# Token-tile router logits, three extra fp32 matmuls ahead of the expert blocks, and row work moved between stages

## The chip, the cores and the metric

The kernel runs on one core of a Trainium2 chip. The metric is the device time of one execution in microseconds, the median of several. A core has five engines that run their own instruction streams and wait for one another by semaphores: TensorE (matmuls and transposes), VectorE, ScalarE, GpSimd and SyncE (SP), which here only issues DMAs.

## What is computed

Two layers of a hybrid decoder over 1024 tokens of width 1024, in fp32, and a last RMSNorm:

```python
h = rms_norm(x, attn_norm[l])
q, k, v, g_out, gk_low, u, vg, x_in, b_gate, c_gate = jnp.split(h @ w_in[l], split_points, axis=-1)
mixed = jnp.concatenate([gla(q, k, v, g_out, gk_low), gmlp(u, vg), conv(x_in, b_gate, c_gate)], axis=-1)
x = x + mixed @ w_out[l]
h = rms_norm(x, ffn_norm[l])
x = x + hier_moe(h, ...)   # best of 4 groups, then the best 2 of its 8 experts; each: silu(h@w_gate) * (h@w_up) @ w_down
```

The mixture of experts sorts the 2048 (token, choice) pairs by expert into blocks of 128 rows, padded per expert. Every block gathers its rows, goes through one expert and scatters its result; the next stage adds the two results of a token with their weights.

## The kernel before

Each layer has three blocks of code with a barrier behind each: `mixer` (projections and the three mixers), `route` (the router, with the table that says which row stands in which block) and `experts`. `final` stands at the end. A token tile is 128 tokens; X[:, j, :] is tile j of 8, kept in SBUF throughout.

**mixer.** The 1024 tokens go in two halves of four tiles. A half runs the column groups gk_u, qk, v, g, vg, conv0, conv1, out0, out1, each in 8 chunks (one for 128 rows of the weight). SP loads a chunk into w_raw (4 buffers, line 345), ScalarE rounds it to w_hi (5 buffers, line 605), GpSimd makes w_lo = w_raw - w_hi (line 374), and TensorE multiplies in three products, hi x hi, hi x lo, lo x hi (line 586). ScalarE's stream is written out by hand: `high_to(half, name, k)` emits the roundings up to that chunk, and the reads of finished tiles (`tile_out`, line 643) stand between. GpSimd takes the low parts in order, with a few small operations between them: two powers that stand ahead of the low parts of conv0 chunk 4 (`hr`, line 396) and chunk 6 (`gr`, line 400), and `row_rstds` for the second half ahead of vg chunk 4. The attention steps of a half run while g and vg are multiplied; VectorE masks the scores (line 815), updates the state (824) and squares the heads (806, 807). At the start of the second layer the results of the experts are loaded (YT) and added to X (`add_experts`, line 146); the four tiles of the second half are loaded behind the first four weight chunks and added before VectorE's bias addition (line 775). ScalarE squares the second half's rows behind the v tiles of the first half.

**route.** ScalarE squares all eight row tiles (1101). TensorE transposes X tile by tile (1125); VectorE (1186) and ScalarE (1105) copy the transposes to XT. VectorE scales the router weights by the norm gain once the five small loads are there (1192). The logits are computed with the 36 weight columns as the stationary side and 512 tokens as the moving one (1132): 16 fp32 products, and an fp32 product shows as two passes in the trace. They come out as 36 x 512, are copied (1111) and transposed back to tokens (1147). The normed rows are made for the gather: VectorE scales five tiles (1197), ScalarE and GpSimd the other three (1108, 1090), and SP stores all eight to h_rows (1075). Then VectorE runs a chain of small operations, each waiting for the one before (lines 1200 to 1298): group, two experts, weights, ranks within an expert, and the table of slots. The table is a product of one-hot matrices in bf16: hot_b (1279), hot_v (1283 on VectorE for one half of the columns, 1092 on GpSimd for the other) and hot_p (1286) are made, and 16 matmuls (1167) sum them.

**experts.** 32 blocks, more or less, in a loop of pairs. GpSimd gathers the rows of a block (1397) and scatters its result (1422), TensorE transposes the rows (1585), multiplies by gate and up (1595 to 1597) and, after ScalarE's silu, by down (1624 to 1626). ScalarE and VectorE split every weight into hi and lo (1464, 1526); the down weights have one buffer, which is split for block b while block b is worked on. The first gather can only be issued once the block has begun.

## Time and profile before

| | us |
|---|---|
| median of 3 runs | 1652.49 (1650.72 to 1653.18) |
| the profiled execution, its own time | 1650.34 |
| its span, first to last instruction | 1648.5 |

| engine | busy us | share of the span |
|---|---|---|
| TensorE, matmuls | 1481.6 | 90% |
| VectorE | 1020.8 | 62% |
| ScalarE | 881.0 | 53% |
| GpSimd | 642.7 | 39% |

Layer 0: mixer from 0 to 412 us, route to 462, experts to 798. Layer 1: mixer to 1218, route to 1267, experts to 1604, and the last norm to the end. The mean granted clock of TensorE is 0.954 of full speed; 1.0 is 2.4 GHz, and 0.5 is 1.2 GHz. Busy shares are means over stretches with different limits, so they have to be read stage by stage. In a timeline row the numbers are start and length in us; square brackets at the end give how long the engine had stood idle before, and who released it. A row that ends in x4 stands for four instructions, and its length runs to the end of the last.

### The profile page before, as it was taken

How to read it: one execution, taken by the hardware profiler on the slowest of the kernel's cores; microseconds unless marked ns; L12 is line 12 of the kernel's file. 1: busy time of each engine (PE TensorE's matmuls, PEld its weight loads, DVE VectorE, ACT ScalarE, POOL GpSimd, SP SyncE). 2: the span in 40 equal slices, each digit the busy share in tenths (PEclk: the TensorE clock that was granted, in tenths of full speed). 3: DMA queues.
4: the chain of work that ended last, by engine and by line, in shares of the span. 5: the costliest groups of instructions: out<-in, count | busy, mean ns of one | idle time of the engine just before them, and what ended most of it. 6: DMA issues, size and time to landing. Idle time of an engine off the chain costs nothing. (4 is left out here: it accounts for less than half of the span.)

```text
span 1648.5 us, 23335 instructions
## 1 busy us (share of the span) xinstructions
PE 1481.6 (90%) x7558; PEld 1187.6 (72%) x7558; DVE 1020.8 (62%) x1444; ACT 881.0 (53%) x1395; POOL 642.7 (39%) x501
## 2 busy tenths in 40 slices
PE   7999999999669999999399999999993999999970
PEld 6877887777358887778387878878761788777750
DVE  2326321361879999999462442224448899999957
ACT  6623444331458788877363343523342788787842
POOL 5536345353323332222274544525522234322313
PEclk9999999999879999999699999999996999999985
DMA  6323233231579999997632232313335999999937
GB/s 210 84 51 93 69 91 90 55 87 58 200 271 354 379 380 373 359 371 272 243 112 68 63 107 73 98 53 76 104 110 187 340 361 364 367 374 378 371 132 307
DMA packets 139760, 335.31 MB, mean 203 GB/s; under 512 B 28176, under 2 KB 61232, under 8 KB 131504
## 3 DMA queue, kind: packets, MB, share of 16 engines
q1 hardware_dynamic: 118960, 294.56, 51.4%
q0 software_dynamic: 19008, 33.60, 5.5%
q10 hardware_dynamic: 1728, 6.29, 1.0%
q8 instruction: 40, 0.66, 0.2%
q14 instruction: 24, 0.20, 0.0%
HBM read 323.88 MB, written 46.14 MB: 224 GB/s over the span
## 5 line engine op out<-in xcount | busy, mean ns | idle before, releaser
L374 POOL TENSOR_TENSOR w_lo<-w_raw,w_hi 128x512 fp32r<-128x512 f32 (+3 forms) x288 | 354.4, 1247 | 389.8 <-ACT w_hi L605 389.8
L1526 DVE TENSOR_TENSOR gu_lo<-R_gu,gu_hi 128x1024 fp32r<-128x1024 f32 x256 | 298.5, 1218 | 18.8 <-ACT gu_hi L1464 18.8
L1464 ACT ACTIVATE gu_hi<-R_gu 128x1024 fp32r<-128x1024 f32 x256 | 253.4, 1054 | 79.6 <-DMA R_gu<-in_w_up_dram 44.0
L605 ACT ACTIVATE w_hi<-w_raw 128x512 fp32r<-128x512 f32 (+3 forms) x288 | 154.9, 559 | 198.7 <-PE bank L586 174.6
L1397 POOL DMA_INDIRECT XB<-h_rows,idx_in x68 | 108.3, 1592 | 286.7 <-PE bank L1585 260.2
L1595 PE MATMUL bank<-gu_hi,xT_hi 128*128 128x512 f32 x512 | 207.8, 406 | 12.1 <-DVE xT_lo L1532 11.8
L1597 PE MATMUL bank<-gu_hi,xT_lo 128*128 128x512 f32 x512 | 201.6, 394 | 0.0
L1596 PE MATMUL bank<-gu_lo,xT_hi 128*128 128x512 f32 x512 | 201.0, 393 | 0.0
L586 PE MATMUL bank<-w_hi,hT_hi 128*128 128x512 f32 (+2 forms) x512 | 179.2, 350 | 2.1 <-DVE hT_lo L752 1.0
L586 PE MATMUL bank<-w_hi,hT_lo 128*128 128x512 f32 (+2 forms) x512 | 173.0, 338 | 0.0
L586 PE MATMUL bank<-w_lo,hT_hi 128*128 128x512 f32 (+2 forms) x512 | 173.0, 338 | 0.0
L1422 POOL DMA_INDIRECT y_rows<-YB,idx_out x64 | 94.3, 1474 | 189.1 <-DVE YB L1573 176.3
L1526 DVE TENSOR_TENSOR dn_lo<-R_dn,dn_hi 128x1024 fp32r<-128x1024 f32 x128 | 151.4, 1224 | 8.7 <-ACT dn_hi L1464 8.4
L586 PE MATMUL bank<-hT_hi,w_hi 128*128 128x512 f32 x320 | 128.4, 401 | 0.2 <-POOL w_lo L374 0.2
L1464 ACT ACTIVATE dn_hi<-R_dn 128x1024 fp32r<-128x1024 f32 x128 | 128.5, 1059 | 0.0
L1595 PEld LDWEIGHTS bank<-gu_hi,xT_hi 128*128 128x128 f32 x512 | 97.0, 189 | 40.5 <-issue 18.4
L586 PE MATMUL bank<-hT_hi,w_lo 128*128 128x512 f32 x320 | 125.0, 391 | 0.0
L586 PE MATMUL bank<-hT_lo,w_hi 128*128 128x512 f32 x320 | 124.8, 390 | 0.0
L815 DVE COPY_PREDICATED PT<-causal,bank 128x256 f32<-128x256 int32 x32 | 12.5, 446 | 161.4 <-PE bank L471 161.4
L1624 PE MATMUL bank<-dn_hi,hbT_hi 128*128 128x512 f32 x256 | 106.7, 417 | 6.1 <-DVE dn_lo L1526 6.1
L1597 PEld LDWEIGHTS bank<-gu_hi,xT_lo 128*128 128x128 f32 x512 | 96.9, 189 | 21.1
L586 PEld LDWEIGHTS bank<-w_hi,hT_hi 128*128 128x128 f32 x512 | 96.5, 189 | 20.4 <-issue 5.5
(238 smaller groups left out, 2856.8 us busy)
## 6 DMA issues: line engine op xcount, KB each, us to landing
R_gu<-in_w_gate_dram SPq DMA_DIRECT2D x128, 512.0 KB, 6.4
R_gu<-in_w_up_dram SPq DMA_DIRECT2D x128, 512.0 KB, 14.6
R_dn<-in_w_down_dram SPq DMA_DIRECT2D x64, 1024.0 KB, 13.8
w_raw<-in_w_in_dram SPq DMA_DIRECT2D x96, 256.0 KB, 2.7
w_raw<-in_w_out_dram SPq DMA_DIRECT2D x64, 256.0 KB, 2.7
w_raw<-in_w_in_dram SPq DMA_DIRECT2D x64, 192.0 KB, 2.5
YT<-y_rows SPq DMA_DIRECT2D x20, 512.0 KB, 10.7
h_rows<-Hr SPq DMA_DIRECT2D x16, 512.0 KB, 2.8
```

The source lines that it names most:

```text
L374: g.tensor_tensor(w_lo[:, n % SPLIT, 0:ncols], raw, hi.bitcast(F32), ALU.subtract).then_inc(w_lo_ready, 1)
L586: ins = mm(dst, a, b, start=(kk == 0 and m == 0), stop=(kk == KT - 1 and m == 2))
L605: a(w_hi[:, n % SPLIT, 0:ncols], w_raw[:, n % RAW, 0:ncols], ACT.Copy).then_inc(w_hi_ready, 1)
L815: v.copy_predicated(out=PT[:].rearrange("p (a b) c -> p b a c", b=2)[:, b], mask=causal2, data=banks[6 + b][:, 0:2 * P].rearrange("p (a c) ...
L1397: g.indirect_dma_start(out=XB[s][:], out_offset=None, in_=h_dram[:, :], in_offset=bass.IndirectOffsetOnAxis(ap=idx_in[s][:, 0:1], axis=0), ...
L1422: g.indirect_dma_start(out=y_dram[:, :], out_offset=bass.IndirectOffsetOnAxis(ap=idx_out[s][:, 0:1], axis=0), in_=YB[s][:], in_offset=None ...
L1464: a(hi, raw, ACT.Copy).then_inc(unit_hi[u], 1)
L1526: v.tensor_tensor(lo, raw, hi.bitcast(F32), ALU.subtract).then_inc(unit_lo[u], 1)
L1595: mm(bk_gu[s][:], xT_hi[:, k, :], gu_hi[s][:, k, :], start=first, stop=False)
L1596: mm(bk_gu[s][:], xT_hi[:, k, :], gu_lo[s][:, k, :], start=False, stop=False)
L1597: ins = mm(bk_gu[s][:], xT_lo[:, k, :], gu_hi[s][:, k, :], start=False, stop=last)
L1624: mm(bk_y[o][:], hbT_hi[:, m, :], dn_hi[:, m, cols], start=first, stop=False)
```

## The change

Router:
- Each token tile's logits are computed as soon as its transposes are copied, with the 128 x 128 transposed tile as the stationary side and the 36 weight columns as the moving one: 64 fp32 products instead of 16. The copy of the logits and the transposes back go.
- XT is copied half by ScalarE, half by VectorE, for all tiles.
- Only the second half's rows are squared, scaled and stored here: scaled by ScalarE, multiplied by the gain on GpSimd, four tiles.
- The one-hot matrices are fp32, one hot_v with the row number (`row_no`) takes the place of two, and the table product has 51 columns instead of 102.

mixer:
- The first half's rows are squared (ScalarE, between the gk_u roundings of the second half), their norms taken (GpSimd, ahead of qk chunk 0), scaled (VectorE, into buffers not yet in use: Q, VG and O) and stored by SP between the loads of the second half's v chunks; ScalarE waits for the stores before it writes Q.
- The loads of the second half's X or YT tiles go out one by one behind the weight chunks 8, 10, 12 and 14.
- In layer 1 the additions to the second half's tiles stand in the attention steps of the first half.
- ScalarE's squares of the second half's tiles stand behind the vg tiles, with Z as their scratch; GpSimd takes their norms ahead of conv0 chunk 7, and VectorE's convolution waits for the squares.

experts:
- TensorE runs three fp32 matmuls, 128 x 128 by 128 x 512, into bank 7, which nothing else uses there, while the first rows are gathered.
- The down weights of the last block are split in the block before it, ahead of that block's y copy.

```diff
                         for half in range(HALVES):
+                            if half:
+                                for i in range(HT_):
+                                    high_to(half, "gk_u", 3 + i)
+                                    act.wait_ge(x_final, i + 1)
+                                    if i:
+                                        act.wait_ge(ffn_sumsq, i)
+                                    square_row(flat_of(VG), i, ffn_sumsq, ffn_ss)
                             high_to(half, "qk", 2)
...
-                            if half + 1 < HALVES:
-                                for i in range(HT_):
-                                    act.wait_ge(sumsq, (half + 1) * HT_ + i)
-                                    square(half + 1, i, VG[:].rearrange("p i c -> p (i c)"))
...
                             for i in range(HT_):
                                 tile_done(act, half, "vg", i)
                                 tile_out(half, VG[:, i, :], "vg", i, ACT.Gelu_apprx_tanh, slice(0, GM_W))
+                            if half + 1 < HALVES:
+                                for i in range(HT_):
+                                    act.wait_ge(sumsq, (half + 1) * HT_ + i)
+                                    square(half + 1, i, Z[:].rearrange("p f t -> p (f t)"))
...
-                            if (half, name, k) == (0, "vg", 4):
-                                row_rstds(pool, link, slice(HT_, NT), sumsq, rstd_ready)
+                            if (half, name, k) == (0, "conv0", 7):
+                                pool.wait_ge(sumsq, NT)
+                                row_rstds(link, slice(HT_, NT), rstd_ready)
+                            if (half, name, k) == (1, "qk", 0):
+                                pool.wait_ge(ffn_sumsq, HT_)
+                                row_rstds(link, slice(0, HT_), ffn_rstd_ready, ffn_ss, ffn_rstd)
...
+                            if half:
+                                dve.wait_ge(ffn_rstd_ready, HT_)
+                                dve.wait_ge(row_gain_loaded, 16)
+                                for i in range(HT_):
+                                    v.scalar_tensor_tensor(out=row_buf[i], in0=X[:, i, :], scalar=ffn_rstd[:, i:i + 1],
+                                                           in1=row_gain, op0=ALU.mult, op1=ALU.mult).then_inc(row_ready, 1)
...
+                                if L and half == 0:
+                                    add_experts(dve, link, YT[HT_ + i], HT_ + i, x_loaded[HT_ + i], added)
...
+                            dve.wait_ge(sumsq, HALVES * HT_)
...
-                                for j in range(HT_, NT):
-                                    load_rows(j)
+                            if n == NCHUNK:
+                                sp.wait_ge(um_tr, 2)
+                                sp.dma_start(row_gain, ffn_norm[bass.ds(L, 1), :].broadcast_to([P, D])
+                                             ).then_inc(row_gain_loaded, 16)
+                            i = n - NCHUNK - 2 * KT
+                            if 0 <= i < HT_:
+                                sp.wait_ge(row_ready, i + 1)
+                                sp.dma_start(h_dram[i * P:(i + 1) * P, :], row_buf[i]).then_inc(rows_stored, 16)
+                            late = n - 2 * RAW
+                            if late >= 0 and late % 2 == 0 and late // 2 < HT_:
+                                load_rows(HT_ + late // 2)
...
                         for j in range(NT):
-                            if j:
-                                act.wait_ge(sumsq, j)
-                            a(sq[:], X[:, j, :], ACT.Square, accum_out=ss[:, j:j + 1]).then_inc(sumsq, 1)
-                        for j in range(ON_DVE, NT):
+                            if j < HT_:
+                                if j:
+                                    act.wait_ge(sumsq, j)
+                                square_row(sq[:], HT_ + j, sumsq, ss)
                             act.wait_ge(x_tr, j + 1)
                             dst, src = xT_part(j, 0)
                             a(dst, src, ACT.Copy).then_inc(xT_act, 1)
...
+                        def logits_of(j):
+                            copied(pe, j)
+                            for k in range(KT):
+                                ins = mm(bk_log[:, j * NLOG:(j + 1) * NLOG], XT[:, k, j * P:(j + 1) * P], w_rg[:, k, :],
                                          start=(k == 0), stop=(k == KT - 1))
+                            ins.then_inc(logits, 1)
+
+                        for j in range(NT):
                             x_transpose(j)
+                            if j == 3:
+                                pe.wait_ge(w_ready, 1)
+                            if j >= 3:
+                                logits_of(j - 3)
+                        for j in range(NT - 3, NT):
+                            logits_of(j)
...
-                        dve.wait_ge(rstd_ready, 1)
-                        dve.wait_ge(gain_loaded, 16)
-                        for j in range(ROWS_DVE):
-                            v.scalar_tensor_tensor(out=Hr[:, j, :], in0=X[:, j, :], scalar=rs[:, j:j + 1],
-                                                   in1=gain[:], op0=ALU.mult, op1=ALU.mult).then_inc(row_dve, 1)
-                        dve.wait_ge(logits_tr, 1)
+                        dve.wait_ge(rstd_ready, HT_)
+                        dve.wait_ge(logits, NT)
...
+                        link(v.tensor_tensor(hot_b[:], iota_row[:, 0:NCOL].unsqueeze(1).broadcast_to([P, NQ, NCOL]),
+                                             high[:].unsqueeze(2).broadcast_to([P, NQ, NCOL]), ALU.is_equal))
+                        v.tensor_tensor(hot_v[:], hot_b[:], row_no[:].rearrange("p j k -> p (j k)").unsqueeze(2)
+                                        .broadcast_to([P, NQ, NCOL]), ALU.mult).then_inc(hot_v_ready, 1)
...
-                            for u in range(GU_UNITS, UNITS):
-                                high(u, s, i + 1, b + 1)
+                            if next_ahead:
+                                for u in range(GU_UNITS, UNITS):
+                                    high(u, s, i + 1, b + 1)
...
                             if next_ahead:
                                 silu(1 - s, b + 2)
+                            if next_ahead and not second_ahead:
+                                for u in range(GU_UNITS, UNITS):
+                                    high(u, 1 - s, i + 1, b + 2)
...
+                        for _ in range(WARM):
+                            ins = mm(bk_warm[:], ident[:], X[:, 0, 0:BANK], start=True, stop=True)
+                        ins.then_inc(warmed, 1)
                         x_transpose(0, 1)
```

## Rows read from the trace of the kernel before

**Rows 1.** Busy by stage: start:end, length; PE, PEld, DVE, ACT, POOL busy; clock, DMA, GB/s.
```profile
230.00:412.00 182.00, 178.97 (x950) 143.18 (x948) 61.78 (x91) 60.03 (x105) 81.74 (x63) 1.00 0.26 71
...
440.00:461.00 21.00, 3.42 (x27) 2.43 (x27) 17.99 (x58) 0.44 (x2) 1.55 (x1) 0.51 0.58 210
...
830.00:860.00 30.00, 29.81 (x144) 23.97 (x144) 22.22 (x13) 16.63 (x30) 24.61 (x13) 1.00 0.39 107
```

**Rows 2.** Timeline of the router's first part in layer 0: start, length, engine, line.
```profile
419.21 0.45 DVE L1192 TENSOR_TENSOR w_rg<-w_rt,ffn_gain_col 128x288 f32<-128x288 f32 x1
...
426.51 10.49 PE L1132 MATMUL bank<-XT,w_rg 128*36 128x512 f32 x24
...
427.23 12.37 DVE L1197 SCALAR_TENSOR_TENSOR Hr<-X,rs,ffn_gain 128x1024 f32<-128x1024 f32 x5
...
440.83 0.18 DVE L1206 TENSOR_TENSOR eq<-LG,m 128x32 f32<-128x32 f32 x1
```

**Rows 3.** The same timeline, SP's issue of the last bias load.
```profile
415.14 0.43 SPq L1064 DMA_DIRECT2D b_rt<-in_b_router_expert_dram  x1
```

**Rows 4.** DMA issues of that moment: KB each, us from issue to landing.
```profile
b_rt<-in_b_router_expert_dram SPq DMA_DIRECT2D x1, 16.0 KB, 4.0
```

**Rows 5.** Timeline of TensorE's weight loads for the transposes of the logits.
```profile
436.93 0.33 PEld L1147 LDWEIGHTS bank<-ident,LT 36*128 36x128 f32 x4 [0.83 <-issue]
```

**Rows 6.** Timeline of the start of the expert blocks in layer 0, TensorE.
```profile
467.39 1.97 PE L1585 MATMUL bank<-ident,XB 128*128 128x128 f32 x8 [7.84 <-DMA XB<-h_rows,idx_in]
...
470.77 0.79 PE L1595 MATMUL bank<-gu_hi,xT_hi 128*128 128x512 f32 x1 [1.41 <-DVE xT_lo L1532]
```

**Rows 7.** The router's row operations by line: ns min/median/max, first and last start.
```profile
L1090 POOL TENSOR_TENSOR Hr<-Hr,ffn_gain x6: 2356/3320/3323, 428.4 to 1239.2; 128x1024 f32<-128x1024 f32 x6
...
L1197 DVE SCALAR_TENSOR_TENSOR Hr<-X,rs,ffn_gain x10: 1271/3358/3419, 427.2 to 1243.6; 128x1024 f32<-128x1024 f32 x10
```

**Rows 8.** A copy of two columns in the mixer of layer 1, by tile.
```profile
L852 DVE COPY Hc<-halo x1: 973/973/973, 946.1 to 946.1; 128x2 f32<-128x2 f32 x1
```

**Rows 9.** Timeline of the router's table in layer 0.
```profile
453.49 1.01 DVE L1279 TENSOR_TENSOR hot_b<-iota_b,high 128x816 bf16<-128x816 bf16 x1
454.53 1.82 DVE L1283 TENSOR_SCALAR hot_v<-hot_b,tok 128x816 bf16<-128x816 bf16 x1
...
457.63 0.84 PE L1167 MATMUL bank<-hot_v,hot_p 128*128 128x102 bf16 x8 [7.31 <-DVE hot_p L1286]
...
459.58 0.21 DVE L1291 TENSOR_SCALAR hole<-bank 128x51 f32<-128x51 f32 x1 [0.96 <-PE bank L1167]
```

**Rows 10.** Busy by stage at the first expert products of layer 0, as in rows 1.
```profile
470.80:474.20 3.40, 3.40 (x8) 2.72 (x9) 3.38 (x6) 3.40 (x4) 1.39 (x1) 0.50 1.00 376
```

**Rows 11.** Timeline behind the vg tiles, first half of layer 1, ScalarE and GpSimd.
```profile
936.52 0.96 ACT L605 ACTIVATE w_hi<-w_raw 128x384 fp32r<-128x384 f32 x2
939.00 0.53 ACT L605 ACTIVATE w_hi<-w_raw 128x384 fp32r<-128x384 f32 x1 [1.52 <-PE bank L586]
...
938.43 2.52 POOL L374 TENSOR_TENSOR w_lo<-w_raw,w_hi 128x384 fp32r<-128x384 f32 x2
940.91 3.35 POOL L400 TENSOR_TENSOR gr<-gs,minus_half 128x16 f32<-128x16 f32 x1
944.23 5.77 POOL L374 TENSOR_TENSOR w_lo<-w_raw,w_hi 128x384 fp32r<-128x384 f32 x5
```

**Rows 12.** Timeline of ScalarE's squares in the router of layer 0, two of eight.
```profile
413.76 1.06 ACT L1101 ACTIVATE sq<-X 128x1024 f32<-128x1024 f32 x1
...
414.94 1.06 ACT L1101 ACTIVATE sq<-X 128x1024 f32<-128x1024 f32 x1
```

**Rows 13.** Timeline of VectorE in the attention steps of layer 1.
```profile
895.82 0.79 DVE L815 COPY_PREDICATED PT<-causal,bank 128x256 f32<-128x256 int32 x2 [8.03 <-PE bank L471]
```

**Rows 14.** Timeline of VectorE at the start of the second half of layer 1.
```profile
1043.23 1.54 DVE L775 TENSOR_SCALAR Z<-bank,gk_bias 128x512 f32<-128x512 f32 x2 [21.12 <-PE bank L450]
```

**Rows 15.** Timeline of TensorE in the last expert block of layer 0.
```profile
787.77 0.47 PE L1624 MATMUL bank<-dn_hi,hbT_hi 128*128 128x512 f32 x1 [3.03 <-DVE dn_lo L1526]
```

More of the change, by code:

```diff
@@ L763, in _ @@
                             hT_low(0, k, k)
-                        if L:
-                            for j in range(HT_, NT):
-                                add_experts(dve, link, YT[j], j, x_loaded[j], added)
                         dve.wait_ge(state_zero, 2)
@@ L909, in add_out @@
                                                     ).then_inc(bank_read[t % RING], 1)
+                                    if g == 1 and half + 1 < HALVES:
+                                        dve.wait_ge(bank_read[t % RING], t // RING + 2)
+                                        dve.sem_inc(x_final, 1)
                             if half + 1 < HALVES:
@@ L1105, in _ @@
                             a(dst, src, ACT.Copy).then_inc(xT_act, 1)
[L1106 to L1111 removed]
+                        act.wait_ge(rstd_ready, HT_)
+                        for i in range(HT_):
+                            j = HT_ + i
+                            a(Hr[:, i, :], X[:, j, :], ACT.Copy, scale=rs[:, j:j + 1]).then_inc(row_scaled, 1)
                         act.wait_ge(g_dif_ready, 1)
@@ L1559, in body @@
                                             ).then_inc(hbT_lo_ready, 1)
-                            for u in range(GU_UNITS, UNITS):
-                                low(u, s, b + 1)
+                            if next_ahead:
+                                for u in range(GU_UNITS, UNITS):
+                                    low(u, s, b + 1)
                             dve.wait_ge(yb_free[s], i + 1)
@@ L1569, in body @@
                                 hidden(1 - s, b + 2)
+                            if next_ahead and not second_ahead:
+                                for u in range(GU_UNITS, UNITS):
+                                    low(u, 1 - s, b + 2)
                             if second_ahead:
```

144 lines of the change are left out of this document (52 added, 92 removed).

## The prediction

> **What bounds the kernel now.** I read the busy time by stage first, then the order of time in the stages that the diff touches, and last the durations of single lines. In the long stretches of the projections TensorE sets the time: it is busy for 179 of 182 us in one of them, with ScalarE at 60 and GpSimd at 82 [rows 1]. There a removed instruction of ScalarE or GpSimd is worth nothing, but a chunk that comes late to TensorE costs its whole lateness. Between them lie stretches that belong to other engines: in the router's second part TensorE works 3.4 of 21 us and VectorE 18, with a clock of 0.51 [rows 1]. The router and the first expert block are the places where time can be won; the projections are where it can be lost. Everything below is per layer, told for the layer whose rows are shown; there are two.
>
> **Router, first part.** Before, VectorE scaled five of the eight row tiles from 427.23 for 12.37 us while GpSimd multiplied three others, and the first comparison of the routing chain stood at 440.83 [rows 2]. The change takes the five away and leaves GpSimd four. What is late next has three candidates.
> TensorE: the scaled router weights need the last bias load, issued at 415.14 [rows 3] and landed 4.0 us later [rows 4], so 419.1, and 0.45 us on VectorE: 419.6. (Before, six copies hid that wait, and the scaling stood at 419.21 [rows 2].) From there the order is written out: four logit tiles and four tiles of transposes until the eighth is transposed, and four logit tiles more. A logit tile is 8 fp32 products of two passes each, so 16 passes with 128 stationary and 36 moving columns. No row has that form. From below stands the return transpose with 36 moving columns, four loads in 0.33 us of which the last is 0.14: 0.063 us each [rows 5]; from above the transposes with 128 moving columns, eight in 1.97 us at the low clock of which the last is about 0.42 [rows 6]: 0.22 us, 0.11 at the high one. I take 0.072, near the first because its moving side is the same: 1.15 us a tile, bounds 1.0 and 1.7. With 0.9 us for a tile of transposes the eighth is done at 419.6 + 4 x 1.15 + 4 x 0.9 = 427.8 and the last logits at 432.7.
> GpSimd: it starts after ScalarE's copy and scaling of that tile (0.6 + 1.1 us and hand-over), 429.7. Its multiply takes 2.36 us at least, and up to 3.32 beside VectorE's; VectorE's own took 1.27 alone and 3.36 beside it [rows 7]. The two took turns. Even a copy of 2 columns took 0.97 us beside GpSimd's splits [rows 8]. The routing chain is mostly tensor-tensor operations in SBUF, so it gets about one of them in per multiply: four multiplies at 2.25 and 0.65 us of chain between them end at 439.4, and there the comparison goes on. Saved: 440.8 - 439.4 = 1.4 us, and 2.1 in the other layer, whose bias load lands 0.6 us sooner; 1.8 us on average (bounds -0.6 and 2.4 by the price of a pass).
> The page "SBUF — State Buffer" of the Trainium skill, section "SBUF: two separate sides", says that VectorE operations with two SBUF inputs and GpSimd operations that read SBUF exclude each other for whole instructions; the rows above agree, and the sum without that rule would be the first rival below.
>
> **Router, table.** Before, 6.1 us from the first comparison to the first use of the table (453.49 to 459.58), with 16 products in two groups of 0.84 us at the low clock [rows 9]. After, one fp32 multiply (1.0 us) stands where a multiply held up by GpSimd's took 1.82, so the first half is ready 0.8 us sooner; but the products are 32 fp32 passes, at the low clock. Bounds: 0.08 us a pass, as in the rows, and 0.22 as in [rows 6]. With 0.12 (twice 0.063): ready at 3.35, two groups of 1.9, hand-over 0.2: 7.35 instead of 6.1, less 0.25 for the dropped operation. Cost 1.0 us (bounds -0.3 and 4).
>
> **First expert block.** TensorE waits for the gathered rows until 467.39, transposes for 1.97 us and begins the products at 470.77 [rows 6]; until 474.2 they run at clock 0.50, eight in 3.4 us [rows 10], so 0.43 us apart, and at the high clock half of it. The three extra fp32 matmuls are six passes; a pass of 512 columns took 10.49/24 = 0.43 us at the high clock [rows 2], so 0.86 at the low one and 5.2 us in all: they end about when the rows land, so they delay nothing, and TensorE is then busy without a gap from 462.1 until the transposes end; before, the clock rose at 474.2, when it had worked without a gap since 470.77. So I expect the high clock at the first product. Saved: about 0.7 us on the transposes and 8 to 9 times 0.2, 1.6 to 2 us: 2.5 (bounds 1 and 3.3). VectorE's second slot of weights ends early enough (476.1, less what the transposes save) to pass it on.
>
> **Projections, the second half's squares.** They leave the place after the v tiles and go behind the vg tiles. There ScalarE splits the chunks conv0 4 and 5 at 936.52, right behind the vg tiles, and GpSimd, after a power operation, makes their low parts from 938.43, then a second power operation (940.91, 3.35 us), and conv0 6 from 944.23 [rows 11]. A conv0 chunk is nine products, so about 2.0 us of TensorE. The split of conv0 6 waited until 938.4 for the end of chunk conv0 1 [rows 11]; so TensorE needs conv0 4 at 942.5 and conv0 6 at 946.5. Four squares at 1.18 us each, start to start [rows 12], put the split at 941.2 and the low part at 941.8 to 943.2: 0.7 us late. The second low part ends at 944.9, the power at 948.1, conv0 6 at 949.1: 2.7 us late altogether. The norm of four tiles, now ahead of conv0 7 (1.3 us), brings 0.3 more. Nothing gives it back, since VectorE's convolution starts from the same TensorE tiles. Cost 3.0 us (bounds 0 and 4.6).
>
> **At nothing.** The second half's additions move among the attention steps of the first, where VectorE stood idle 8.03 us [rows 13]; two additions of the same size as the router's scalings take at most 3.4 us each beside GpSimd [rows 7]. TensorE was busy 29.8 of the 30 us in which they ran before [rows 1], so their old place gains nothing, nor do the loads that move with them (bounds: a gain of 1 us and a loss of 1). The first half's squares, powers and four scalings at the start of the second half end by 1039, VectorE is not needed before 1043.23 [rows 14]; SP passes the four stores between loads of v chunks. Without this cover each would cost up to 1 us. In the last block the weight split moves ahead of the y copy and of hbT: TensorE waited 3.03 us there until 787.77 [rows 15]; split, copy and hbT_lo now end at 787.7: 0, bounds -0.4 and 1.
>
> **Sum.** -1.8 + 1.0 - 2.5 + 3.0 = -0.3 us a layer, -0.6 for both. The profiled execution took 1650.3 us (span 1648.5), so 1649.7; the median of the runs is 2.2 above it: 1651.9.
>
> **Rivals.**
> Small operations slip past GpSimd: then the comparison follows the logits, at 434.0, 5.3 us sooner a layer: 1641.3. For it: the chain's operations are short. Against: the copy of 2 columns [rows 8]. 15%.
> The squares don't hold TensorE up, because the low parts come earlier than I count: 6 us less, 1645.9. For it: five stages of lead; against: the second power operation, which already leaves only 1.1 us. 17%.
> Slower: a pass with 128 fp32 stationary columns costs as much as one of the transposes, 0.11 us and 0.22 at the low clock [rows 6]. Place: 64 passes ahead of GpSimd's first multiply, 32 in the table. 64 x 0.038 + 32 x 0.10 = 5.6 us a layer: 1663. It turns the sum slower from about 0.09 us a pass. 16%.
> The page "TensorE: Matmul & The Clock Gate" of the Trainium skill, section "LDWEIGHTS (loading the stationary operand)", gives columns/1.2 ns whatever the rows, an estimate of 107 ns for 128 columns, which is this rival; the 36-row load of 128 columns at 0.063 us [rows 5] speaks against it.
> The short logit passes let TensorE's clock fall to its low level in the router's first part: tiles of 2.0 and 1.75 us, 6.8 us a layer: 1665.5. For it: the clock is low in all of the router's second part [rows 1]. 9%.
>
> **Numbers.** The forecast has 43%, with a range of its own of 1647 to 1657. About 0.2%, 3.3 us, is what a measurement of this kernel can tell from no change. The first two rivals and a fifth of the forecast are faster: 41%; the last two and a tenth of the forecast slower: 29%; the rest, 30%, is no difference. The range runs from 1641, which leaves out half of the first rival, to 1661, which leaves out the last and half of the third.
>
> **What would show it.** Right: GpSimd's four multiplies back to back with chain operations wedged between them; the comparison 1 to 2 us earlier in the stage; logit loads 0.06 to 0.08 us apart; the clock high when the first gate products start; a gap of TensorE ahead of conv0 6. Wrong: no such gap, chain operations of 0.2 us beside the multiplies, or a clock that falls again before the products.

## The result, and the profile after

The changed kernel takes 1688.61 us (median of 6 runs, 1676.83 to 1690.85), the kernel before 1652.47 (1650.72 to 1654.53): ratio 1.020, 95% interval 1.0172 to 1.0228. It is 36 us slower where I had forecast no change. Its runs lie in two groups: two at 1676.8 and 1679.9 with a mean granted clock of 0.946 and 0.945, four at 1687.6 to 1690.9 with 0.937 to 0.939. The profiled execution is the one of 1679.93 us.

The head of its page:
```profile
span 1678.1 us, 23819 instructions
PE 1515.1 (90%) x7778; PEld 1236.0 (74%) x7778; DVE 1002.5 (60%) x1428; ACT 884.6 (53%) x1401; POOL 638.2 (38%) x507
PEclk9999999999789999999699999999975999999985
```
TensorE is busy 1515 us where it was 1482, and the slices of low clock in the second layer are deeper. From the starts of instructions in the two timelines, layer by layer (us; "table" ends with the first use of the table):

| stretch | before, layers 0 / 1 | after | change | forecast |
|---|---|---|---|---|
| projections, to the router's first transposes | 412.6 / 405.5 | 414.7 / 408.0 | +2.1 / +2.5 | +3.0 |
| router, to the first rank product | 34.3 / 34.1 | 35.9 / 48.0 | +1.6 / +13.9 | -1.8 |
| table | 12.7 / 12.7 | 17.0 / 17.0 | +4.3 / +4.3 | +1.0 |
| to the second expert block's transposes | 18.5 / 18.5 | 15.9 / 15.7 | -2.5 / -2.9 | -2.5 |
| second to 32nd block | 294.2 / 295.0 | 297.0 / 296.3 | +2.7 / +1.3 | 0 |
| behind that | 40.3 / 70.2 | 40.0 / 72.5 | -0.2 / +2.3 | 0 |

The router's first part in layer 0, timeline, all engines (answers to [rows 2]):
```profile
414.70 5.35 PE L1149 MATMUL bank<-ident,X 128*128 128x128 f32 x32 [2.21 <-PEq L121]
...
422.00 0.46 DVE L1203 TENSOR_TENSOR w_rg<-w_rt,ffn_gain_col 128x288 f32<-128x288 f32 x1 [2.10 <-DMA b_rt<-in_b_router_expert_dram]
...
422.51 1.98 PE L1156 MATMUL bank<-w_rg,XT 128*128 128x36 f32 x16 [2.46 <-DVE w_rg L1203]
424.32 1.07 PE L1149 MATMUL bank<-ident,X 128*128 128x128 f32 x8
...
433.07 8.22 PE L1156 MATMUL bank<-w_rg,XT 128*128 128x36 f32 x64
...
435.05 9.51 POOL L1119 TENSOR_TENSOR Hr<-Hr,ffn_gain 128x1024 f32<-128x1024 f32 x4 [12.52 <-ACT Hr L1135]
...
442.61 1.99 DVE L1221 TENSOR_TENSOR hot<-LG,m 128x32 f32<-128x32 f32 x1
444.53 0.18 DVE L1213 TENSOR_TENSOR eq<-LG,m 128x32 f32<-128x32 f32 x1
```
Sixteen passes of a logit tile take 1.70 us (425.23 to 426.93 of the same timeline), 0.107 us each, and not 0.072. The bias load holds up the weights' scaling until 422.00, so the first pass stands 7.8 us after the stage's start, where I had 7.0. So the last tile of transposes ends 3 us later in the stage than I had it, and with it GpSimd's start (435.05). GpSimd's four multiplications run 2.38 us each; VectorE's subtraction on 32 elements a partition takes 1.99 us beside the last of them, and the comparison follows at 444.53. From GpSimd's start to the comparison I had 9.7 us, and 9.5 it is; but the comparison stands 29.8 us into the stage, 1.6 later than in the kernel before.

The same place in layer 1, TensorE:
```profile
1228.54 2.81 PE L1149 MATMUL bank<-ident,X 128*128 128x128 f32 x24 [2.06 <-PEq L121]
1231.94 1.06 PE L1149 MATMUL bank<-ident,X 128*128 128x128 f32 x8 [0.59 <-DVE XT L1200]
1235.16 3.63 PE L1156 MATMUL bank<-w_rg,XT 128*128 128x36 f32 x16 [2.16 <-DVE w_rg L1203]
1238.60 1.95 PE L1149 MATMUL bank<-ident,X 128*128 128x128 f32 x8
...
1255.38 13.71 PE L1156 MATMUL bank<-w_rg,XT 128*128 128x36 f32 x64
```
and the busy times of such stretches, columns as in [rows 1]:
```profile
414.70:435.10 20.40, 17.94 (x147) 17.70 (x148) 8.23 (x14) 10.03 (x18) 3.13 (x5) 0.92 0.52 189
...
1228.50:1247.80 19.30, 16.51 (x93) 16.09 (x93) 6.69 (x12) 7.49 (x14) 3.34 (x4) 0.65 0.59 200
1247.80:1276.60 28.80, 21.32 (x102) 21.18 (x103) 8.06 (x27) 7.07 (x9) 9.29 (x4) 0.50 0.19 74
```
Behind a wait of 2.16 us every pass takes twice as long: the clock is at 1.2 GHz, though TensorE works without a gap from 1235.16 on until the logits end. That is 12 us more than in layer 0, where the wait was longer (2.46 us) and the clock stayed high behind it.

The table in layer 0 and the start of its expert blocks (answers to [rows 9] and [rows 6]), the same timeline:
```profile
457.20 1.01 DVE L1286 TENSOR_TENSOR hot_b<-iota_row,high 128x816 f32<-128x816 f32 x1
458.24 1.01 DVE L1288 TENSOR_TENSOR hot_v<-hot_b,row_no 128x816 f32<-128x816 f32 x1
...
460.54 7.04 PE L1185 MATMUL bank<-hot_v,hot_p 128*128 128x51 f32 x32 [6.51 <-DVE hot_p L1292]
...
467.62 0.21 DVE L1297 TENSOR_SCALAR hole<-bank 128x51 f32<-128x51 f32 x1 [6.09 <-PE bank L1185]
...
469.85 4.48 PE L1615 MATMUL bank<-X,ident 128*128 128x512 f32 x6 [2.27 <-PEq L121]
...
475.35 1.16 PE L1598 MATMUL bank<-ident,XB 128*128 128x128 f32 x8 [1.02 <-DMA XB<-h_rows,idx_in]
...
477.92 0.50 PE L1608 MATMUL bank<-gu_hi,xT_hi 128*128 128x512 f32 x1 [1.41 <-DVE xT_lo L1541]
```
The 32 passes of the table take 7.04 us at the low clock, 0.22 each. The extra matmuls end a microsecond before the rows land; the transposes then take 1.16 us where they took 1.97, and the products start at the high clock.

The projections of layer 1, GpSimd and TensorE (answers to [rows 11]):
```profile
952.22 3.36 POOL L421 TENSOR_TENSOR gr<-gs,minus_half 128x16 f32<-128x16 f32 x1
...
955.55 0.99 POOL L390 TENSOR_TENSOR w_lo<-w_raw,w_hi 128x384 fp32r<-128x384 f32 x1
...
956.60 0.50 PE L607 MATMUL bank<-hT_hi,w_hi 128*128 128x512 f32 x1 [1.33 <-POOL w_lo L390]
```
The gap ahead of conv0 6 is there, with the second power in front of the low part. The last block of layer 0 (answers to [rows 15]):
```profile
796.19 0.50 PE L1640 MATMUL bank<-dn_hi,hbT_hi 128*128 128x512 f32 x1 [3.17 <-DVE hbT_lo L1566]
```
The other order of the last block moved its wait from one producer to the other, 3.03 to 3.17 us.

### The profile page after: what moved, and what is told of

The parts are those of the page before. It is cut to its first block and busy times, and to the rows that moved or that the text cites. A ratio compares the mean times of both kernels' runs of the same rounds, so it can differ in the third digit from the quotient of the medians.

```text
span 1678.1 us, 23819 instructions
## 1 busy us (share of the span) xinstructions
PE 1515.1 (90%) x7778; PEld 1236.0 (74%) x7778; DVE 1002.5 (60%) x1428; ACT 884.6 (53%) x1401; POOL 638.2 (38%) x507
## 5 line engine op out<-in xcount | busy, mean ns | idle before, releaser
L1608 PEld LDWEIGHTS bank<-gu_hi,xT_hi 128*128 128x128 f32 x512 | 96.0, 188 | 40.3 <-issue 18.8
L1609 PEld LDWEIGHTS bank<-gu_lo,xT_hi 128*128 128x128 f32 x512 | 96.2, 188 | 18.2
```

The lines of the kernel that those rows point to most:

```text
L1608: mm(bk_gu[s][:], xT_hi[:, k, :], gu_hi[s][:, k, :], start=first, stop=False)
L1609: mm(bk_gu[s][:], xT_hi[:, k, :], gu_lo[s][:, k, :], start=False, stop=False)
```

## The experiments

What I hold: three things cost (fp32 passes with 128 stationary columns, in the table and, by their place ahead of the last transposes, in the logits; a low clock behind TensorE's wait in the router; the squares in the projections), one thing pays (the extra matmuls). Times are medians, each with the kernel before of the same chip and hour beside it; ratios have 95% intervals.

### Is it the standing still that costs the clock?

```diff
 if j == 3:
+    for _ in range(3):
+        mm(bk_rank[:], ident[:], X[:, 0, 0:BANK], start=True, stop=True)
     pe.wait_ge(w_ready, 1)
```


> The changed kernel with three extra fp32 matmuls of 512 columns (into a bank that is free there, result unused) ahead of TensorE's wait for the scaled router weights: they fill the 2.2 to 2.5 us for which TensorE stood still, and save nothing by themselves. Theory A (TensorE's clock falls because TensorE stands still there): the granted clock stays high in the router's first part of both layers, the passes of the logits go 0.107 us apart in layer 1 too (they went 0.214), the comparison of layer 1 comes some 12 us sooner, the total goes from 1680 to about 1668, and the second group of runs at 1688 is gone. Rival B (the short passes themselves, or something else, let the clock fall): 1680 to 1690 as before this edit.

1665.93 us (1664.71 to 1669.45), before 1651.05; ratio 1.0089 (1.0067 to 1.011). No run is in either of the old groups. Layer 1, TensorE:
```profile
1233.56 2.74 PE L1164 MATMUL bank<-X,ident 128*128 128x512 f32 x6
1236.13 1.90 PE L1156 MATMUL bank<-w_rg,XT 128*128 128x36 f32 x16
...
1246.62 9.11 PE L1156 MATMUL bank<-w_rg,XT 128*128 128x36 f32 x64
```
The router's first part takes 35.8 and 35.3 us in the two layers, 12.7 less in layer 1. Matmuls without use, in a gap that they don't shorten, are worth 12 us against the faster group and 23 against the other: theory A for the 12 us. The edit does two things at once, though: TensorE no longer stands still, and what fills the gap are passes of 512 columns. And B has its part. The last 64 passes take 9.11 us, and 6.8 would be the high clock; the busy times there:
```profile
1248.00:1250.00 2.00, 2.00 (x21) 2.00 (x20) 0.00 (x0) 2.00 (x3) 1.41 (x1) 1.00 0.04 8
...
1252.00:1254.00 2.00, 2.00 (x11) 2.00 (x11) 0.00 (x0) 0.86 (x1) 2.00 (x2) 0.50 0.53 217
```
The clock falls in the midst of passes that follow each other without a gap, in layer 0 too (433.07 in the changed kernel: 8.22 us for 64). There it costs next to nothing, since GpSimd's multiplications end later still, at 444.56; in e7 below, which keeps the clock through all 64, the comparison follows GpSimd's last one just the same (445.36 behind 445.38).

```diff
-                                         ).then_inc(router_loaded, 16)
+                                         ).then_inc(bias_loaded, 16)
...
-                                dve.wait_ge(router_loaded, 80)
+                                dve.wait_ge(router_loaded, 48)
...
+                        dve.wait_ge(bias_loaded, 32)
```


> The changed kernel with the scaling of the router weights released by the weights' own loads; the two bias loads have a semaphore of their own, waited for where the bias is added. Theory A (standing still costs the clock): TensorE's gap shrinks from 2.46 to about 0.4 us, the clock stays high in both layers, each layer gains these 2 us as well: about 1664. Rival B (the passes cost the clock): only the 2 us a layer, 1676 or more, with 0.214 us a pass in layer 1.

Four runs: 1662.1, 1662.5, 1674.6, 1674.9 (before 1651.05; ratio 1.0101, 1.0061 to 1.0141). The profile is one of the slower. The last logits of layer 0, and the start of layer 1's:
```profile
431.29 10.72 PE L1157 MATMUL bank<-w_rg,XT 128*128 128x36 f32 x64
...
1232.06 2.54 PE L1157 MATMUL bank<-w_rg,XT 128*128 128x36 f32 x16 [0.40 <-DVE w_rg L1204]
1234.41 1.95 PE L1150 MATMUL bank<-ident,X 128*128 128x128 f32 x8
```
Neither theory as written: the gap shrank to 0.40 us in both layers, layer 0 (33.6 us) kept its clock until about 3 us into the last 64 passes, which take 10.72 us where 6.8 would be the high clock, and layer 1 lost it (45.2 us) a part of the way through the first tile. So doing away with most of the standing still is not enough: behind 0.40 us the clock still fell early in some executions. With the gap filled, none of four runs shows such a loss.

The other half of the question is whether the gap alone is enough:
```diff
 for j in range(NT - 1):
     x_transpose(j)
+    if j == 3:
+        pe.wait_ge(w_ready, 1)
-pe.wait_ge(w_ready, 1)
```


> The kernel before with one wait moved: TensorE waits for the scaled router weights behind the fourth tile's transposes, as the changed kernel does, and not behind the seventh's; the logits keep their old form (36 stationary columns, 512 moving). It stands still for some 2 us there and has nothing else changed. Theory A (standing still there is enough to lose the clock): the clock is low in the router's first part in some runs, 10 us a layer on top: 1660 to 1675, in two groups. Theory B (it takes the standing still and the short passes behind it together): the clock stays high, and the gap costs at most its 2 us a layer: 1651 to 1656.

1655.08 us in 10 runs (1653.23 to 1658.68), before 1652.78; ratio 1.0017 (1.0008 to 1.0026). Layer 0, where the clock did fall:
```profile
419.30 5.38 PE L1125 MATMUL bank<-ident,X 128*128 128x128 f32 x24 [1.66 <-DVE w_rg L1193]
424.62 3.91 PE L1132 MATMUL bank<-XT,w_rg 128*36 128x512 f32 x8
```
The 24 transposes ran at the low clock (2.8 us at the high one), and the long passes behind them at the high one after the first: granted 0.50 from 418.5 to 425.1 and 1.00 behind it. In layer 1, behind the same 1.66 us, the clock stayed high. The time is theory B's; the clock did fall, which B had excluded. A gap can start the fall in either form of the logits. In this form it ended within 7 us; with the 36-column passes of the changed kernel it did not end for 34 us.

It doesn't take 512-column passes to end it. The kernel before has a short fall at the very start of the stage, behind 2.11 us of standing still, and nothing but transposes runs until it is over (columns as in [rows 1]):
```profile
413.10:416.30 3.20, 3.20 (x17) 3.20 (x16) 2.96 (x8) 3.10 (x7) 1.31 (x2) 0.50 0.47 50
416.50:420.00 3.50, 3.29 (x28) 2.70 (x27) 3.50 (x7) 3.40 (x7) 0.00 (x0) 1.00 0.28 107
```

### The price of a pass, and the logits' form

```diff
-w_rg = local("w_rg", [P, KT, NLOG])
+w_rg = local("w_rg", [P, KT, 2 * NLOG])   # the weights twice; 72 columns moved
```


> The changed kernel with the three extra matmuls of e1_fill, and the router weights standing twice side by side, so that each logit pass moves 72 columns in place of 36; the second copy's results are not read. Two scalings of the weights and one more multiplication on VectorE cost about 1 us a layer. Theory A (a pass takes as long as its 128 stationary columns take to load): passes still 0.107 us apart, 1666 plus 2. Rival B (the moving columns and a fixed cost set it): passes 0.15 us apart or more, 5 us a layer on top.

1666.45 us (one run), before 1652.75. Layer 0:
```profile
423.36 2.00 PE L1156 MATMUL bank<-w_rg,XT 128*128 128x72 f32 x16
...
433.91 7.26 PE L1156 MATMUL bank<-w_rg,XT 128*128 128x72 f32 x64
```
The next tiles of 16 take 1.74 us up to what follows them, 0.109 us a pass with 72 moving columns against 0.107 with 36. Twice the moving work changes next to nothing, so the moving side does not set the pace: theory A. The section "LDWEIGHTS (loading the stationary operand)" of the page "TensorE: Matmul & The Clock Gate" of the Trainium skill puts the load of 128 columns at an estimate of 107 ns. The trace agrees at the high clock, with 0.107 us a pass; at the low clock it shows 0.214. The 36-row load of [rows 5], at 0.063 us, is no measure for these passes; why it is shorter, no run shows. Something that no theory named: the last 64 passes take 7.26 us in either layer, so in this one run the clock stayed high to the end of the logits, where e1 lost it.

The form of before, in the changed kernel: LT, its two copies, the eight small transposes and half-sized calls of `logits_of(h, ks)` come back, the rest stays.
```diff
-mm(bk_log[:, j*NLOG:(j+1)*NLOG], XT[:, k, j*P:(j+1)*P], w_rg[:, k, :], ...)
+mm(bk_log[h][0:NLOG, :], w_rg[:, k, :], XT[:, k, h*BANK:(h+1)*BANK], ...)
```


> The changed kernel with the logits formed as before: router weights stationary (36 columns), 512 tokens moving, copied back and transposed. Theory (passes with 128 stationary columns, and the wait and the clock that go with their place, make the router's first part long): TensorE works without a gap at the high clock, and four multiplications on GpSimd in place of VectorE's five scalings leave the comparison 1.4 us sooner after the stage's start than in the kernel before; 1680 falls to about 1661. Rival (GpSimd's multiplications, not the logits, hold up the routing chain): no better than 1664 in the first layer, that is the comparison no sooner than in the changed kernel.

1658.7 us (1654.4 to 1661.44), before 1651.05; ratio 1.0039 (1.0015 to 1.0063). VectorE in layer 0:
```profile
440.68 0.46 DVE L1218 TENSOR_TENSOR LG<-bank,ffn_rstd 128x288 f32<-128x288 f32 x1 [10.92 <-PE bank L1176]
...
441.99 0.18 DVE L1224 TENSOR_TENSOR eq<-LG,m 128x32 f32<-128x32 f32 x1
```
The comparison stands 27.0 us after the stage's first transposes and 26.1 in layer 1; the kernel before has 28.2 [rows 2] and 28.0. So the lighter row work is worth 1.2 and 2.0 us, my size, as long as the logits keep their old form. TensorE is what VectorE now waits for, and GpSimd ended at 440.1, before it.

This edit changes the order too. The old form takes 32 passes of 512 columns, 3.62 + 10.49 = 14.1 us [rows 2 has the longer part]; the 128 short passes take 13.7 us at the high clock. So at the high clock the form alone costs TensorE nothing. What differs is where the passes stand: here seven tiles of transposes come first and the eighth behind 8 of the long passes, and GpSimd starts 15.9 us into the stage (430.85), where it is 20.4 in the changed kernel. A kernel with the short passes in that order was not run, so the share of the order and that of the form are not told apart.

### The table

One-hot tiles in bf16, token and row block as two values, the second made by GpSimd, 16 matmuls of 102 columns: all as before.
```diff
-hot_v = local("hot_v", [P, NQ, NCOL])
+hot_v = local("hot_v", [P, NQ, 2, NCOL], BF16)
```


> The changed kernel with the table of before: one-hot tiles in bf16, two values a pair (token and row block), GpSimd making the second. If the 32 fp32 passes of 0.22 us at the low clock are the cost of the table, it is 4.3 us a layer cheaper: 8.7 us less than the changed kernel, so 1671 where that had 1680. If the cost lay in VectorE's comparisons on fp32 instead of bf16, it would be the same 4 us but shown by VectorE's rows; if the time is hidden, no change.

1677.1 us (1671.99 to 1684.94), before 1651.05; ratio 1.0157 (1.0119 to 1.0195). The two groups of the changed kernel are there again, their means some 6 us lower (1672 and 1683.5, against 1678.4 and 1689.4), where two tables make 8.7. This profile has the low clock in both layers:
```profile
423.11 3.40 PE L1161 MATMUL bank<-w_rg,XT 128*128 128x36 f32 x16 [2.30 <-DVE w_rg L1210]
...
475.03 0.84 PE L1190 MATMUL bank<-hot_v,hot_p 128*128 128x102 bf16 x8 [7.32 <-DVE hot_p L1300]
```
The router's first part takes 48.8 us in layer 0 (35.9 in the changed kernel's profile): this is the second group. The table is back at 12.7 us, 4.33 less, although hot_v takes VectorE 1.82 us here and 1.01 in the changed kernel. The passes were the price: 32 in fp32 at 0.22 us, where 16 in bf16 take 0.84 us for eight.

### The projections

On the kernel before, one move: squares behind the vg tiles, power ahead of conv0 7, VectorE waits for them.
```diff
-        square(half + 1, i, VG...)      # behind the v tiles
+        square(half + 1, i, Z...)       # behind the vg tiles
-if (half, name, k) == (0, "vg", 4):
+if (half, name, k) == (0, "conv0", 7):
```


> The kernel before with one move: the second half's four squares go from behind the v tiles to behind the vg tiles (scratch Z in place of VG), GpSimd's power for them from ahead of vg 4 to ahead of conv0 7, and VectorE waits for the squares ahead of its convolution. Theory A (the squares hold up the splits of conv0 4 and 5, these the release of two weight buffers, and GpSimd's second power then stands ahead of the low part of conv0 6): TensorE waits 1.3 us ahead of conv0 6 and loses 2.4 us in each layer: 1651 goes to 1656. Rival B (the loads and additions moved into the attention steps are the cause): no gap, 1651.

1658.74 us (1657.43 to 1659.34), before 1652.75; ratio 1.003 (1.0018 to 1.0042), 3.0 to 6.9 us. GpSimd and TensorE in layer 1:
```profile
947.81 3.36 POOL L400 TENSOR_TENSOR gr<-gs,minus_half 128x16 f32<-128x16 f32 x1
951.14 0.99 POOL L374 TENSOR_TENSOR w_lo<-w_raw,w_hi 128x384 fp32r<-128x384 f32 x1
...
952.18 0.50 PE L586 MATMUL bank<-hT_hi,w_hi 128*128 128x512 f32 x1 [1.31 <-POOL w_lo L374]
```
The same gap, by this move alone: theory A. The router's first transposes come 2.4 and 2.6 us later in the two layers than in the kernel before, all of what the changed kernel shows (2.1 and 2.5).

### The extra matmuls

On the kernel before, `for _ in range(3): mm(banks[7][:], ident[:], X[:, 0, 0:BANK], start=True, stop=True)` ahead of the first block's transposes, nothing else.

> The kernel before with the three extra fp32 matmuls ahead of the expert blocks and nothing else. Theory A (the stage is bound by its weight transfers, whose chain starts with VectorE's and ScalarE's splits, not with TensorE): the second block's transposes come 2.4 us sooner in each layer, as in the changed kernel, the lead is gone by the last blocks, and the total is the kernel before's 1651, within 1 us. Rival B (TensorE's start sets the stage, as I forecast): 2.4 us a layer less, 1646.

1647.28 us (1643.9 to 1650.49), before 1652.75; ratio 0.9965 (0.9953 to 0.9978), 3.6 to 7.8 us less. My theory A, taken from single profiles (the changed kernel's lead of 2.5 us over the kernel before is gone by the last block in layer 0), fell; my forecast, as rival B, stood. What misled me is scatter. Measured from the first use of the table, and against the profile of before, the 32nd block starts 0.55 us sooner on average in the 22 layers with the extra matmuls and 1.6 us later in the 10 without (all profiles up to e14, the kernel before itself among the 10): the lead of 2 us reaches the end, and one profile lies up to 3 us off.

### Put together

The changed kernel with logits, table and the second half's loads, additions, squares and powers as before:

> The changed kernel with its three costly parts undone: logits with 36 stationary columns as in e4_logits_36, the table in bf16 as in e3_table_bf16, and the second half's loads, additions, squares and powers back in their old places. What stays: the first half's rows scaled and stored by the mixer, four multiplications on GpSimd in place of five scalings on VectorE, the extra matmuls, the last block's order. Theory A (e4 showed the comparison 1.2 and 2.0 us sooner after the stage's start than before): 3.2 us less than the kernel before, 1648 beside its 1651, since these two microseconds lie ahead of the weight transfers' start. Rival B (the lead is given back in the expert blocks too): 1651, no difference.

1648.17 us (1644.13 to 1648.78), before 1652.75; ratio 0.9959 (0.9945 to 0.9973). Faster than both kernels, but no better than e5 shows for the extra matmuls alone. So the same without them (`WARM = 0`):

> e8_best without the three extra matmuls ahead of the expert blocks. e5 put those at 5.5 us of e8's 4.6 to 6.8, so one of the two savings of e8 seems lost. Theory A (the router's saving of 1.2 to 2.1 us a layer, which the trace of e8 shows, reaches the end): 3 us less than the kernel before, 0.998 of it. Theory B (it is given back in the expert blocks, and all of e8's gain is the extra matmuls'): no difference from the kernel before.

1652.83 us in 12 runs (1650.15 to 1656.7), before 1652.78; ratio 1.0001 (0.9992 to 1.0009). Theory B: the router's saving does not reach the end. In this profile layer 1 has it (32.0 us against 34.1) and layer 0 not (35.0 against 34.3), where TensorE waited 2.25 us for a copy of XT and the clock fell for the first logit passes:
```profile
422.57 1.06 PE L1158 MATMUL bank<-ident,X 128*128 128x128 f32 x8 [2.25 <-DVE XT L1217]
423.56 5.29 PE L1165 MATMUL bank<-XT,w_rg 128*36 128x512 f32 x8
```
e8's profile has 3.62 us in place of 5.29, and so have those of e11 and e14 below; e13's has the wait (2.00 us) and 5.32. That is two of these five profiles, in one layer each, and too few to explain the whole loss; it is one candidate, not shown.

Another was the place of the weight buffers: the two tiles that the change adds shift them by 64 bytes.

> The kernel before with an unused tile of 64 bytes a partition ahead of the weight buffers, so that these start at byte 66240 of the partition as in the changed kernel, and not at 66176. Theory A (the place of the buffers slows the transfers of weights): some 4 us more, 1657 beside 1653, lost from about the 13th block of each layer on. Theory B (something else in the changed kernels): no difference.

1653.91 us in 12 runs, before 1653.13; ratio 1.0001 (0.9992 to 1.0009). Theory B.

The last block has a gap of the same kind, and the 12 products behind it ran mostly at the low clock. `if not next_ahead:` three extra matmuls ahead of the wait for hbT_lo, on e8:

> e8_best with three more fp32 matmuls (unused bank) in the last expert block, ahead of TensorE's wait for the low part of the hidden rows, where it stands still for 3.2 us before the block's last 24 products. Theory A (the clock of those products depends on what TensorE did just before): they go 0.23 us apart instead of 0.43 for most of them, 4.2 to 4.8 us become 2.8, 1.4 to 2 us a layer, 3 to 4 in all: 1645 where e8 has 1648. Theory B (they stay at the low clock, or the extra matmuls end late): no change, or 1 us more a layer.

1644.17 us (1643.62 to 1645.19), before 1652.78; ratio 0.995 (0.9937 to 0.9963). Layer 0:
```profile
784.26 2.74 PE L1654 MATMUL bank<-X,ident 128*128 128x512 f32 x6
787.59 0.50 PE L1663 MATMUL bank<-dn_hi,hbT_hi 128*128 128x512 f32 x1 [0.59 <-DVE hbT_lo L1586]
787.93 0.39 PE L1664 MATMUL bank<-dn_lo,hbT_hi 128*128 128x512 f32 x1
```
From the start of the first of these 12 products to that of the last it takes 2.64 us in both layers, where the kernel before had 4.19 in both (the other kernels without these matmuls have 2.6 to 4.9, so the clock was high there now and then). Theory A; the times say the same, 1644.17 beside e8's 1648.17, though the intervals of the two ratios overlap. With the row statistics in a tile that is there anyway, and with the buffers on a multiple of 512 bytes:

> e11_best_tail with the sums of squares and the reciprocal roots of the rows kept in the tile of the token weights, which is not in use at the time: no tile is added, and the weight buffers start at byte 66176 as in the kernel before. Theory A: 4 us less than e11, 1640. Theory B: 1644 as e11.

> e11_best_tail with 320 unused bytes a partition ahead of the weight buffers, which then start at byte 66560, a multiple of 512. Theory A: if what matters is an even boundary, 1640 or less; Theory B: 1644 as e11.

1644.2 us (ratio 0.9946, 0.9931 to 0.9961) and 1644.16 us (0.994, 0.9925 to 0.9955), before 1653.13: as e11. And the kernel before with the two sets of three extra matmuls alone:

> The kernel before with three extra fp32 matmuls ahead of the expert blocks (as e5) and three ahead of TensorE's wait in the last block (as e11), nothing else. Theory A (all that e11 has over the kernel before is its extra matmuls): 0.9945 of the kernel before, 1644 beside 1653, as e11. Theory B (the rows scaled by the mixer and the lighter router are worth their 3 us there): 1647.

1644.7 us (1641.99 to 1646.35), before 1652.72; ratio 0.9948 (0.9936 to 0.9961). That is e11's gain: theory A, as far as intervals of 2 us either way can tell. A third set at the start of the mixer:

> e15 with three more fp32 matmuls at the start of the mixer, released by the first row's sum of squares, some 4 us before the first transposes, which ran at the low clock in layer 1 (eight in 1.97 us) and wait for ScalarE's normalized rows. Theory A (TensorE isn't what is late there: it waits for ScalarE's and GpSimd's row work between the tiles): no difference from e15. Theory B: the transposes at the high clock bring the first projection products 1 us sooner a layer.

1645.5 us, ratio 0.9957 (0.9945 to 0.9969), no better. Layer 1:
```profile
812.13 1.04 PE L430 MATMUL bank<-ident,xn 128*128 128x128 f32 x8
813.62 1.09 PE L430 MATMUL bank<-ident,xn 128*128 128x128 f32 x8 [0.45 <-ACT xn L621]
815.70 1.97 PE L430 MATMUL bank<-ident,xn 128*128 128x128 f32 x16 [0.99 <-ACT xn L621]
```
The transposes are twice as fast and wait for ScalarE's rows in between. The first projection product starts at 818.69, 30.8 us behind the first of the last block's 12 products, where e15 has 31.7: the 0.9 us of theory B are there. At the router's first transposes they are gone (428.4 us in e16, 428.5 in e15). So the end is theory A's, no gain, but not for A's reason alone.

## Why the prediction was wrong

Two steps failed, the price of a short pass and the clock of the router's first part; the rest of the mechanism held. In sum: the forecast was -0.6 us for both layers. The parts as measured are +5.0 for the squares (e6), +2.8 for the router at the high clock (e1: 1.5 and 1.3), +8.7 for the table and -5.8 for the extra matmuls (e5): +10.7. e1, which has the changed kernel without the loss of the clock, is 14.9 us above the kernel before of its own hour (ratio 1.0089, 11 to 18 us). So some 4 us of it stay open; they are of the size of the scatter in the expert blocks. Each layer whose router loses the clock adds 12.7 or 13.0 us (layer 1 of the changed kernel, layer 0 of e3, against e1): 1679 and 1692 from e1's median, where the groups are at 1677 to 1680 and 1688 to 1691.

- **Router, first part** (-1.8): this step failed, twice. "I take 0.072, near the first because its moving side is the same": the pace does not follow the moving side (e7); a pass took 0.107 us, and I chose my row by the wrong operand, against the transposes of [rows 6] that have the same 128 x 128 on the stationary side. 64 passes at 0.035 more are 2.2 of the 3 us by which GpSimd's start is late; the other 0.8 is the bias load, landed later than I had it. That GpSimd's multiplications then hold up the comparison was right, in layer 0. Second, the clock in layer 1, 12.7 us. I had seen that the weights' scaling would no longer be covered by copies and counted its 0.4 us; I gave the clock a rival's 9% and 6.8 us a layer, and the sum nothing; where it fell, it cost 12.7.
- **Table** (+1.0): failed by the same price. I took 0.12 where the bounds went to 0.22, and 0.22 it was: 4.3, a little beyond the upper bound of 4.
- **First expert block** (-2.5): -2.5 and -2.9 at the second block's transposes, the clock high at the first product. e5 gives it at the end, -5.8 for both layers where I had -5.0.
- **Projections** (+3.0): gap ahead of conv0 6, behind the second power, as the prediction said; +2.1 and +2.5, and 5.0 by e6 for both. The size was 0.5 to 0.9 too high: TensorE stood 1.33 us, the rest is short stalls and the slower start behind them. One cause is a row misread: the split of conv0 6 waited until 939.00 [rows 11], and not 938.4. In the kernel before conv0 4 and conv0 6 start at 942.82 and 946.90, 0.3 and 0.4 us later than I had them.
- **At nothing**: the last block's order gained nothing (3.03 to 3.17 us of wait). The moved loads and additions and the first half's rows show no gap of TensorE in the projections, and e6, which has none of them, takes as long there. That the first half's rows gain nothing at the end is e10's result (1.0001); the moved loads and additions were in no run by themselves.
- **Rivals**: the dearer pass (1663, 16%) was right and the clock (1665.5, 9%) was right too. I gave them as alternatives, each with the other at its best, and ended the range below their sum. They are not alternatives: the dear pass is also the short pass with which the clock stayed low, and the clock doubles its price. Together with the clock lost in both layers they are the 1690 that most runs show.

Open: the 4 us of e1; whether the logits' short passes or their order among the transposes cost the 1.5 us a layer at the high clock; why the 1.2 and 2.0 us that e4 shows in the router leave no trace in e10's time; and what exactly in the passes keeps the clock low behind a gap, or lets it fall without one.

## What to carry to other kernels

Price a short matmul by its stationary side: with 128 rows and 128 columns in fp32 a pass cost 0.107 us here at the high clock and twice that at the low one, with 36 moving columns as with 72. Ask too where such passes stand: the 128 of them took no longer than the 32 long ones that they replaced, but half of them stood ahead of work that another engine waited for. Before a stretch of dense or of many small products, look at what TensorE does in the microseconds ahead of it: with a wait of 2 us there the clock fell in some executions and cost 12.7 us, and three matmuls without use in that wait took the loss away. In two other places such matmuls gave 8.6 us of 1653 (e15); in a third, where TensorE then waited for another engine, nothing (e16). When two costs of a change meet in the same instructions, price them together before the range is set.

## What I had not expected of the hardware

Behind a gap, TensorE stayed at the low clock through 34 us of passes without another gap (layer 1: granted 0.65 and 0.50), so being busy by the profile's measure did not bring it back; and in e1 it fell in the midst of such passes. With twice the moving columns, at the same pace, e7 kept it in both layers of its one run. The fall is not the same in every execution: with a gap of 2.2 to 2.5 us it struck one layer or both, with one of 0.40 us it was 12 us in two runs of four, in the same program. And the stretch of expert blocks scatters: from the first use of the table to the 32nd block, profiles of kernels with the same code there lie up to 4 us apart in the same layer (311.5 to 315.3 us in layer 0, 309.6 to 313.4 in layer 1, with the extra matmuls). A lead or loss there is to be read from many runs, not from one pair of profiles.
